# The chunked recurrence of an RWKV-7 layer, in 64x64 products on quadrants of TensorE

**Trace summary.** One profiled execution on the slowest core, in us unless ns is written; L12 is line 12 of the kernel. 1 busy time (PEld: TensorE's weight loads), 2 busy tenths in 40 slices (PEclk: granted clock), 3 DMA queues, 4 the chain that ended last, 5 costly groups with the idle time before them and its releaser, 6 DMA issues.

```text
span 2044.4 us, 29623 instructions
## 1 busy us (share of the span) xinstructions
PE 1917.6 (94%) x9448; PEld 1590.1 (78%) x9448; DVE 1596.6 (78%) x2106; ACT 1269.1 (62%) x1724; POOL 143.8 (7%) x158
## 2 busy tenths in 40 slices
PE   6989879899998989879889999999999999999998
PEld 5778867688876778767778888888888888888886
DVE  5866577565567865577489899999999999999997
ACT  4642455255555533454267878788787887778785
POOL 2021220000002021300030000000000000000000
PEclk9989989999999989989989999999999999999999
DMA  7620025265545401025279999999999999999994
GB/s 247 199 74 32 32 82 189 75 187 186 187 158 183 155 32 42 21 95 173 69 280 372 345 359 346 364 369 338 364 348 352 381 337 362 357 349 359 352 368 165
DMA packets 223318, 474.58 MB, mean 232 GB/s; under 512 B 16121, under 2 KB 40841, under 8 KB 222561
## 3 DMA queue, kind: packets, MB, share of 16 engines
q1 hardware_dynamic: 218768, 458.49, 63.0%
q0 software_dynamic: 3472, 13.65, 2.0%
q10 hardware_dynamic: 960, 1.10, 0.2%
HBM read 468.44 MB, written 1.05 MB: 230 GB/s over the span
## 4 chain that ended last, share of the span: by engine, by line
PE 80%; DVE 12%; ACT 4%; issue 2%; DMA 1%; POOL 0%; DVEq 0%; ACTq 0%; POOLq 0%
PE psum L426 22%; PE psum L428 22%; PE psum L427 22%; DVE w_lo L387 3%; PE psum L450 3%; PE psum L630 2%; PE psum L910 2%; ACT w_hi L374 2%; DVE SH L1518 1%; PE psum L957 1%; PE psum L801 1%; DMA SH<-proj 1%; DVE st L1495 1%; DVE NB L1489 1%; DVE st L1492 1%
## 5 line engine op out<-in xcount | busy, mean ns | idle before, releaser
L426 PE MATMUL psum<-w_hi,h_hi 128*128 128x512 f32 (+1 forms) x1776 | 709.4, 399 | 31.4 <-DVE w_lo L387 29.3
L427 PE MATMUL psum<-w_lo,h_hi 128*128 128x512 f32 (+1 forms) x1776 | 697.1, 393 | 0.0
L428 PE MATMUL psum<-w_hi,h_lo 128*128 128x512 f32 (+1 forms) x1776 | 696.6, 392 | 0.0
L426 PEld LDWEIGHTS psum<-w_hi,h_hi 128*128 128x128 f32 x1776 | 338.6, 191 | 112.6 <-DVE w_lo L387 28.1
L428 PEld LDWEIGHTS psum<-w_hi,h_lo 128*128 128x128 f32 x1776 | 338.4, 191 | 72.6
L427 PEld LDWEIGHTS psum<-w_lo,h_hi 128*128 128x128 f32 x1776 | 338.8, 191 | 67.9 <-issue 0.7
L387 DVE SCALAR_TENSOR_TENSOR w_lo<-ring,col,w_hi 128x512 fp32r<-128x512 f32 (+1 forms) x296 | 221.9, 796 | 139.8 <-ACT w_hi L374 137.7
L374 ACT ACTIVATE w_hi<-ring,col 128x512 fp32r<-128x512 f32 (+1 forms) x296 | 193.0, 704 | 167.1 <-PE psum L428 160.2
L403 DVE TENSOR_TENSOR w_lo<-ring,w_hi 128x1024 fp32r<-128x1024 f32 x144 | 172.3, 1220 | 7.7 <-ACT w_hi L399 3.2
L399 ACT ACTIVATE w_hi<-ring 128x1024 fp32r<-128x1024 f32 x144 | 151.9, 1060 | 40.9 <-PE psum L428 40.9
L403 DVE TENSOR_TENSOR w_lo<-dproj,w_hi 128x1024 fp32r<-128x1024 f32 x120 | 145.8, 1222 | 17.1 <-ACT w_hi L399 13.3
(11 more groups left out here) (318 smaller groups left out, 2613.8 us busy)
## 6 DMA issues: line engine op xcount, KB each, us to landing
ring<-in_expert_w_gu SPq DMA_DIRECT2D x128, 512.0 KB, 5.4
SH<-in_expert_w_gu SPq DMA_DIRECT2D x120, 512.0 KB, 5.9
proj<-in_expert_w_gu SPq DMA_DIRECT2D x104, 512.0 KB, 6.2
dproj<-in_expert_w_gu SPq DMA_DIRECT2D x72, 512.0 KB, 5.9
dproj<-in_expert_w_down SPq DMA_DIRECT2D x72, 512.0 KB, 5.0
ring<-in_expert_w_down SPq DMA_DIRECT2D x64, 512.0 KB, 5.3
ring<-in_in_proj SPq DMA_DIRECT2D x48, 512.0 KB, 4.2
ring<-in_dense_w_gu SPq DMA_DIRECT2D x88, 256.0 KB, 3.0
```

The lines of the kernel that those rows point to most:

```text
L426: pe.matmul(o, h[0], w[0], start=start, stop=False, skip_group_check=True)
L427: pe.matmul(o, h[0], w[1], start=False, stop=False, skip_group_check=True)
L428: return pe.matmul(o, h[1], w[0], start=False, stop=stop, skip_group_check=True)
```

**Timings so far.**

| | before |
|---|---|
| time, median of 3 runs (lowest, highest) | 2051.18 us (2049.44, 2051.59) |
| time of the profiled execution | 2046.28 us, span 2044.4 us |
| TensorE busy, matmuls (x instructions) | 1917.6 us, 94% (x9448) |
| VectorE busy | 1596.6 us, 78% (x2106) |
| ScalarE busy | 1269.1 us, 62% (x1724) |
| GpSimd busy | 143.8 us, 7% (x158) |
| granted TensorE clock, mean | 0.971 of full speed |
| chain that ended last, by engine | PE 80%, DVE 12%, ACT 4% |

**Task.**

```python
def rwkv7_step(state, inp):
    r, w, k, v, kk, a = inp
    sa = jnp.einsum('bhij,bhj->bhi', state, -kk)
    state = state * w[:, :, None, :] + sa[..., None] * (kk * a)[:, :, None, :] + v[..., None] * k[:, :, None, :]
    y = jnp.einsum('bhij,bhj->bhi', state, r)
    return state, y

def rwkv7_time_mix(p, v_first, ...):
    ...   # r, k, v, decay, a, g from the projected columns; 8 heads of 64
    state0 = jnp.zeros((B, RWKV_HEADS, RWKV_HEAD, RWKV_HEAD), f32)
    _, y = lax.scan(rwkv7_step, state0, xs)
    ...   # group norm, bonus, gate

def reference(x, mem, positions, ...):
    for l in range(DEPTH):                                  # DEPTH = 2
        h = rms_norm(x, mix_norm[l])
        proj = h @ w_in                                     # (256, 1024) @ (1024, 3328 or 3360)
        y_rwkv, v_l = rwkv7_time_mix(...)
        y_diff = diff_attention(...)                        # 4 heads of 128, two softmax maps
        x = x + jnp.concatenate([y_rwkv, y_diff], axis=-1) @ out_proj[l]
        x = x + memory_cross_attention(...)                 # 256 memory tokens
        h = rms_norm(x, ffn_norm[l])
        if l % 2 == 0:
            x = x + swiglu(h, dense_w_gu[l // 2], dense_w_down[l // 2])
        else:
            x = x + moe_swiglu(h, ...)                      # 8 experts, top 2
    return x
```

**Patch.** The eight heads' matrices are kept as 128x64: the first chunk's 64x64 block in partitions 0 to 63, the second's in partitions 64 to 127. Each product on them becomes one 64x64 product per head and chunk, laid on the quadrant of TensorE that its rows and its output's partitions give, in the order `QUADS`; products that take different halves of the rows write to different banks. The masks are loaded in the same 128x64 form. All five masked matrices `Cm` of a tile are made by GpSimd in a row, before the levels, for eight heads at once. The transposes of a level are four of 128x128 for all heads, also at level 0, where the masked transpose of before falls away. VectorE now takes `X` out of its banks, where ScalarE did. The first and the second part of `y` and the term of the state that doesn't need `SA` are accumulated in open banks, and `y` is one bank for each chunk.

```diff
+for _n, _w in (("ident", P), ("mask_in", 2 * P), ("lvl", 5 * P), ("neg1", P), ("tri", P), ("tri_s", P),
                ("causal", 384), ("bd", P), ("last", 2), ("ones", P), ("utri", P), ("iota", P), ("freq", 8)):
     CST[_n] = (_at, _w)
     _at += _w
 NCST = _at
...
+        QUADS = [(0, 0), (1, 1), (0, 1), (1, 0)]
+
+        def side_of(i):
+            return slice(64 * i, 64 * i + 64)
...
-        mats = SH[:, :].rearrange("p (h q t) -> p h q t", h=8, q=4)
-        Tm = hT[:, 0:1024].rearrange("p (h t) -> p h t", h=8)
-        TTm = hT[:, 1024:2048].rearrange("p (h t) -> p h t", h=8)
-        Xm = NB[:, KK, :].rearrange("p (h t) -> p h t", h=8)
-        Cm = NB[:, A_, :].rearrange("p (h t) -> p h t", h=8)
+        mats = SH[:, 0:2048].rearrange("p (h q t) -> p h q t", h=8, q=4)
+        Cm = SH[:, 2048:4096].rearrange("p (v h t) -> p v h t", v=4, h=8)
+        C4 = NB[:, A_, 0:512].rearrange("p (h t) -> p h t", h=8)
+        Tm = hT[:, 0:512].rearrange("p (h t) -> p h t", h=8)
+        TTh = hT[:, 512:1024].rearrange("p (b c t) -> p b c t", b=4, c=2)
+        TTm = hT[:, 1024:1536].rearrange("p (h t) -> p h t", h=8)
+        Xm = NB[:, KK, 0:512].rearrange("p (c b t) -> p c b t", c=2, b=4)
         aiT = W1[:, 0:512].rearrange("p (b t) -> p b t", b=4)
...
-                    for h in (0, 2, 4, 6, 1, 3, 5, 7):
-                        b, r = h // 2, slice(64 * (h % 2), 64 * (h % 2) + 64)
-                        bank = open_work(("m12", l, t, h))
-                        pe.matmul(bank[:, 0:256], bT[r, b, :], arT[r, b, :, :].rearrange("p q t -> p (q t)"), start=True, stop=True)
-                        B.filled(pe.matmul(bank[:, 256:512], kT[r, b, :], arT[r, b, :, :].rearrange("p q t -> p (q t)"),
-                                           start=True, stop=True), ("m12", l, t, h))
-                    for par in range(2):
-                        r = slice(64 * par, 64 * par + 64)
-                        bank = open_work(("m3", l, t, par))
+                    for g in range(2):
+                        banks = [open_work(("m12", l, t, 2 * g + par)) for par in range(2)]
+                        for b in (2 * g, 2 * g + 1):
+                            for c, par in QUADS:
+                                r, cs, a = side_of(par), side_of(c), 256 * (b % 2)
+                                rhs = arT[r, b, :, cs]
+                                for lhs, a in ((bT, a), (kT, a + 128)):
+                                    last = pe.matmul(banks[par][cs, a:a + 128].rearrange("p (q t) -> p q t", q=2), lhs[r, b, cs], rhs,
+                                                     start=True, stop=True)
+                                if b % 2 and (c, par) in QUADS[2:]:
+                                    B.filled(last, ("m12", l, t, 2 * g + par))
+                    banks = [open_work(("m3", l, t, par)) for par in range(2)]
+                    for b in range(4):
+                        for c, par in QUADS:
+                            r, cs = side_of(par), side_of(c)
+                            last = pe.matmul(banks[par][cs, b * HD:(b + 1) * HD], arT[r, b, 0, cs], bT[r, b, cs], start=True, stop=True)
+                            if b == 3 and (c, par) in QUADS[2:]:
+                                B.filled(last, ("m3", l, t, par))
+
+                    for j in range(4):
+                        B.wait_evacuated(pe, ("m12", l, t, j))
+                    pe.wait_ge(v_ready, l + 1)
+                    banks = [open_work(("U", l, t, c)) for c in range(2)]
+                    for h in range(8):
+                        hs = slice(h * HD, (h + 1) * HD)
+                        for c in range(2):
+                            cs = side_of(c)
+                            last = pe.matmul(banks[c][cs, hs], mats[cs, h, 2, :], pv[cs, t, 2 * RW + h * HD:2 * RW + (h + 1) * HD],
+                                             start=True, stop=True)
+                            if h == 7:
+                                B.filled(last, ("U", l, t, c))
+                    some(kv if t else rest, 1)
+
+                    for lv in range(5):
+                        b2, w = 2 << lv, 32 if lv < 4 else 64
+                        if lv:
+                            for par in range(2):
+                                B.wait_evacuated(pe, ("Z", l, t, lv - 1, par))
+                        else:
+                            pe.wait_ge(t_ready, TT * l + t + 1)
+                        transposes(("TT", l, t, lv), [Tm[:, 2 * b:2 * b + 2, :].rearrange("p h t -> p (h t)") for b in range(4)])
+                        pe.wait_ge(c_ready, 5 * (TT * l + t) + lv + 1)
+                        banks = [open_work(("X", l, t, lv, c)) for c in range(2)]
                         for b in range(4):
-                            last = pe.matmul(bank[:, b * P:(b + 1) * P], arT[r, b, 0, :], bT[r, b, :], start=True, stop=True)
-                        B.filled(last, ("m3", l, t, par))
-
-                    for par in range(2):
-                        for h in range(par, 8, 2):
-                            B.wait_evacuated(pe, ("m12", l, t, h))
-                    pe.wait_ge(v_ready, l + 1)
-                    bank = open_work(("U", l, t))
-                    for h in range(8):
-                        last = pe.matmul(bank[:, h * HD:(h + 1) * HD], mats[:, h, 2, :], pv[:, t, 2 * RW + h * HD:2 * RW + (h + 1) * HD],
-                                         start=True, stop=True)
-                    B.filled(last, ("U", l, t))
-                    some(kv if t else rest, 1)
-
-                    def X_(lv, g):
-                        pe.wait_ge(c_ready, 10 * (TT * l + t) + lv * 2 + g + 1)
-                        if lv == 0:
-                            pe.wait_ge(t_ready, TT * l + t + 1)
-                        else:
-                            B.wait_evacuated(pe, ("Z", l, t, lv - 1, g))
-                        bank = open_work(("X", l, t, lv, g))
-                        for h in range(4 * g, 4 * g + 4):
-                            last = pe.matmul(bank[:, (h % 4) * P:(h % 4 + 1) * P], Cm[:, h, :], Tm[:, h, :], start=True, stop=True)
-                        B.filled(last, ("X", l, t, lv, g))
-
-                    for lv in range(5):
-                        b2 = 2 << lv
-                        for g in range(2):
-                            if lv:
-                                B.wait_evacuated(pe, ("Z", l, t, lv - 1, g))
-                                transposes(("TT", l, t, lv - 1, g), [Tm[:, h, :] for h in range(4 * g, 4 * g + 4)])
-                            X_(lv, g)
+                            for c, par in QUADS:
+                                r, cs, h = side_of(par), side_of(c), 2 * b + par
+                                o = banks[c][r, b * w:(b + 1) * w]
+                                if lv < 4:
+                                    last = pe.matmul(halves(o, b2), Cm[cs, lv, h, :], half_cols(Tm[cs, h, :], b2, 0), start=True, stop=True)
+                                else:
+                                    last = pe.matmul(o, C4[cs, h, :], Tm[cs, h, :], start=True, stop=True)
+                                if b == 3 and (c, par) in QUADS[2:]:
+                                    B.filled(last, ("X", l, t, lv, c))
...
-                        for g in range(2):
-                            B.wait_evacuated(pe, ("X", l, t, lv, g))
-                            if lv:
-                                B.wait_evacuated(pe, ("TT", l, t, lv - 1, g))
-                            bank = open_work(("Z" if lv < 4 else "ZT", l, t, lv, g))
-                            for h in range(4 * g, 4 * g + 4):
-                                o = halves(bank[:, (h % 4) * 64:(h % 4 + 1) * 64], b2)
+                        for c in range(2):
+                            B.wait_evacuated(pe, ("X", l, t, lv, c))
+                        B.wait_evacuated(pe, ("TT", l, t, lv))
+                        z = "Z" if lv < 4 else "ZT"
+                        banks = [open_work((z, l, t, lv, par)) for par in range(2)]
+                        for b in range(4):
+                            for c, par in QUADS:
+                                r, cs = side_of(par), side_of(c)
+                                o = banks[par][cs, b * 32:(b + 1) * 32]
                                 if lv < 4:
-                                    last = pe.matmul(o, TTm[:, h, :], half_cols(Xm[:, h, :], b2, 0), start=True, stop=True)
+                                    last = pe.matmul(o, TTh[r, b, c, :], Xm[r, c, b, 0:32], start=True, stop=True)
                                 else:
-                                    last = pe.matmul(o, Xm[:, h, :], half_cols(TTm[:, h, :], b2, 1), start=True, stop=True)
-                            B.filled(last, ("Z" if lv < 4 else "ZT", l, t, lv, g))
-                    for g in range(2):
-                        B.wait_evacuated(pe, ("ZT", l, t, 4, g))
-
```

(169 more changed lines are left out.)

21 lines of the change are left out of this document (12 added, 9 removed).

**After the run.** Run time went down by 1.1%.

The changed kernel takes 2027.5 us (2025.58 to 2028.12, 4 runs) against 2050.3 us before (4 runs): ratio 0.9891, 95% interval 0.9873 to 0.9908. It is faster by 22.8 us; 60 us were forecast, and 2027.5 lies just outside the range of 1962 to 2026.

What follows compares the result with a forecast made beforehand. The prediction took TensorE to bound the recurrence, only briefly held by VectorE. Entry 6 us, levels 7.5 and `ai` and `SA0` 1.5 made 15 us a tile, 60 for four: 2051 - 60 = 1991 us, range 1962 to 2026.

Steps and rivals of the forecast that it cites:

- the entry: From a tile's first products to level 0, 14.0 us before: shorter work on VectorE was to take 6 us off each tile.
- the levels: The levels of a tile in the recurrence: 1.5 us off each, five times, 7.5 us a tile.
- the products `ai` and `SA0`: In each tile of the recurrence, these products were to give 1.5 us more.
- `y` and the state: In each tile, to come out even: twice the products in one quadrant against a bank less.
- The quadrants overlap: In a level's products on TensorE: X and Z at about 0.9 us each if the halves overlap.
- A level without a projection: In the recurrence, such a level was to fall from 5.95 us, nearly all TensorE, to about 4.4 us.
- this queue: On VectorE between levels: weight splits stand ahead of the subtraction, which waits more; it widened the range above, without a size.
- the saving carry to the end: After the recurrence: savings should reach the end, since the experts keep TensorE full and start later or earlier as a whole.
- The other side: Rival in the recurrence: quadrants don't overlap, every evacuation stands open, `y` products cost more; about 2060 us, slower given 0.09.

**Why the prediction was wrong.**

**The main cause.** The forecast took 60 us off the time, and 23 came. TensorE did get less to do: in the four tiles of the recurrence its busy time falls from 257.0 to 197.7 us, by 59 us. But the tiles get only 27 us shorter in the profiled run, because TensorE waits twice as long in them (65.0 instead of 32.7 us), mostly for evacuations on VectorE. And in these short bursts with waits its granted clock falls: the lower level of 1.2 GHz holds for 98 us of the tiles instead of 38. With the waits filled with products of the identity, the changed kernel took 2003.4 instead of 2027.5 us and spent 27 us of the tiles at the lower level. The old kernel with its longest waits filled got 4 us faster and spent 25 us there. So at about equal clocks the change is worth some 40 us instead of 23, and the lower clock accounts for some 17 to 20 of the missing 37 us. The rest is read from the traces and not separated by a run: savings on TensorE that ended in a wait for VectorE, and a level that was priced too high.

**Part by part.** Over the four tiles the forecast had 24 us for the entry (from a tile's first products to level 0), 30 us for the levels, 6 us for the products `ai` and `SA0`, and nothing for `y` and the state. In the traces the first three gave about 9.5, 14.5 and 5.6 us, and `y` and the state took 2 us more. So the entry and the levels are the two terms that failed; the third held.

**The quadrants overlap: right, and more than assumed.** The forecast gave `X` and `Z` 0.9 us each from two halves side by side. They took 0.67 us for 32 records at the full clock, and 1.08 us at the lower one; before, a level's `Z` was 16 records in 1.9 us. The Trainium skill, page "TensorEngine Tiling (Array Packing)", section "Key Properties", says that different tiles can load weights and multiply in parallel; the trace agrees: the 64 records of 128 columns that open a tile took 2.13 us, 0.033 us each, while records of 64 columns in one quadrant alone take 0.058 us each.

**A level without a projection: the number nearly held, the saving did not.** The forecast was 4.4 us instead of 5.95, and in the second tile of the first layer level 2 took 4.2 us. But the 5.95 us were a level at the lower clock: there, at a mean clock of 0.74, eight records of `X` took 1.9 us. The same level of the second layer, at a clock of 1.00, took 4.5 us in the old kernel (1.06 us for such eight records) and 3.85 after the change. The forecast compared an old level at the lower clock with a new one at the full clock. And level 0, which has no projection in it either, took 5.09 us before and 5.08 after: its `X` waits 2.41 us for VectorE, which splits the weight block of the entry's projection first. The six levels without a projection in the second tiles of the two layers gave 4.7 us together (31.2 to 26.5), 0.8 each, where 1.5 each were forecast. That the one level came out near 4.4 is partly luck, since it too ran at a mean clock of 0.74.

**The forecast took 1.5 us off all five levels of a tile: the step that failed in the levels.** The same saving was taken for levels with a projection step in them, two of five in a second tile and three in a first one. There, the time from `Z` to the next transposes isn't `Z`'s: it is ScalarE's 1.33 us and VectorE's 1.42 us of splitting a weight block, which start when the projection ends, and then the subtraction. In the second tile of the first layer it was 4.13 us (level 1) and 3.50 us (level 3) before, and 3.57 us in both after, with `Z` itself 1.2 us shorter. Besides, the step's own 12 products took 4.4 or 4.2 us instead of 2.85, for the clock. So these levels went from 11.25 to 9.2 us and from 8.9 to 9.8 us; in the second layer they went from 9.6 to 9.2 and from 8.85 to 9.9 us. The four together gave 0.6 us where 6 were forecast. Over the four tiles the levels gave 14.5 us (156.3 to 141.8) where 30 were forecast. The prediction named this queue, widened the range for it, and took nothing off the sum.

**The forecast took 6 us off the entry: the other step that failed.** In the second tile of the first layer the entry went from 14.0 to 12.7 us. VectorE's list did get as short as forecast, but it starts late: behind the first products it splits a block for 1.42 us after ScalarE's 1.33, so TensorE waited 2.4 and 0.9 us. Then the product for `U` and a projection step ran mostly at the lower clock; the step took 4.7 us, some 1.9 us more than at the full one. With the evacuations put ahead of the split the entry took 8.5 us, half a microsecond from what had been forecast. The prediction had no term for the clock and none for this split. In the first tile of the first layer the entry did fall by 5.7 us (19.8 to 14.1).

**What the splits ahead of the evacuations cost, and what they don't explain.** Putting the subtraction and the masks ahead of the newest split brought the changed kernel from 2027.5 to 1985.6 us, the largest single effect found. It brought the old kernel from 2050.2 to 2006.8 us too, so it is a cost of both kernels, and without it the change is still worth only 21 us. That doesn't clear VectorE's queue altogether: in the new order TensorE waits for the evacuation of `X` behind the postponed split instead (2.62 us in level 2 of the second tile, 1.09 us in the order of before).

**The forecast let the saving carry to the end: 8 us of it didn't.** Outside the tiles the profiled run got 8 us longer. In the run with filled waits it was about 1 us. Why it follows what happens inside the tiles wasn't looked into.

**The other side.** The forecast's rival was that the quadrants don't overlap, with 2060 us. That didn't happen. The same 32 records of 64 columns took 1.9 us in one quadrant and 0.69 us in four.

**What stays open.** With the evacuations ahead of the split the change is still worth only 21 us, with TensorE at 0.85 to 0.88 in the tiles instead of 0.98 to 1.00. Filling the waits there, with 3 products each, cut the time at the lower level from 64 to 24 us but brought only 6 us, in part because the filling itself delayed `Z` where nothing waited. How much a filling of the right length would bring, and how much is waits that no clock shortens, isn't separated.

**What to carry to other kernels.**

Work taken off TensorE becomes time only where TensorE was the last to end in that stage. Look up, level by level, what stands ahead of the next evacuation on the other engines, and whether it starts from something the change doesn't shorten. Read the clock of a row before you price from it, and compare rows at the same clock. Add a term for the clock when a change turns dense work into short bursts with waits: the price falls on everything that runs near, here on projections that weren't touched. And a change of order alone, evacuate first and prefetch after, was worth more (some 42 us) than the change itself, in both kernels.

**What the runs showed of the hardware.**

- **Four products of 64x64 at once.** At the full clock 32 records of 64 columns took 1.9 us in one quadrant (as for `y`, 165.75 to 167.6, 0.058 us each), 1.15 us in two in turn (as for `U`, with the evacuations ahead of the split) and 0.69 us in four in turn. A busy time of this kind holds some 0.2 to 0.3 us of the last record alone; without it, an estimate of the overlap in four quadrants is close to fourfold.
- **Filling the waits raised the clock.** The four tiles hold the same real products in the changed kernel with and without filling; the clock was 0.81 to 0.82 without and 0.93 to 0.97 with it. The Trainium skill, page "TensorE: Matmul & The Clock Gate", section "A second HAM failure mode: psum-queue depth-cycling", describes a kernel whose frequent small pauses between groups of matmuls make the clock go down and up; the trace here agrees, with waits of 0.8 to 2.9 us in the levels and a mean clock of 0.73 in the entry of the first layer's second tile, 1.00 in level 0 behind it and 0.74 in level 2.
- **Doing useless work was faster:** 24 us of 2027.5 came off when products whose result nobody reads were added.
